# Reordering the head of an expert layer: tile 1's square and root ahead of two query moves, and its first four projection steps ahead of tile 0's last two

**Profiler page.** The page is one execution under the profiler, slowest core; times in us unless marked ns, Lnnn a source line. Parts: engine busy times, 40 slices in busy tenths (PEclk is TensorE's granted clock), DMA queues, the critical chain, the costliest instruction groups (busy, mean ns, idle before and its releaser), DMA issues.

```text
span 2355.3 us, 25054 instructions
## 1 busy us (share of the span) xinstructions
PE 2109.2 (90%) x8878; PEld 1368.1 (58%) x8878; DVE 1600.9 (68%) x3314; ACT 806.4 (34%) x1745; POOL 567.3 (24%) x611
## 2 busy tenths in 40 slices
PE   8899999999999999998788787999999987887777
PEld 6689877888888665553333333687665542333332
DVE  7688855688967477765776675556586577667755
ACT  5654454544445422222122212455232212221222
POOL 0000010000003024333333343002133333333331
PEclk9999999999999999999999899999999999998999
DMA  7188933488854579999999999854699999999997
GB/s 289 72 304 321 351 119 117 182 327 322 321 179 144 199 268 416 421 421 421 421 421 421 421 422 421 340 198 158 238 376 421 421 421 422 421 422 421 421 421 303
DMA packets 161355, 772.80 MB, mean 328 GB/s; under 512 B 12983, under 2 KB 13367, under 8 KB 89566
## 3 DMA queue, kind: packets, MB, share of 16 engines
q0 software_dynamic: 80640, 587.24, 60.5%
q1 hardware_dynamic: 80606, 184.17, 21.8%
HBM read 770.27 MB, written 1.10 MB: 327 GB/s over the span
## 4 chain that ended last, share of the span: by engine, by line
DMA 29%; PE 28%; DVE 5%; issue 2%; ACT 1%; POOL 0%; another core or an unknown queue 0%; DVEq 0%; POOLq 0%; ACTq 0%
DMA ring<-in_experts_uv_dram,experts_at 18%; PE experts_first L3179 9%; PE experts_fourth L3179 9%; DMA experts_v_slot<-in_experts_uv_dram,experts_at 6%; DMA experts_spare<-in_experts_uv_dram,experts_at 5%; PE experts_fourth L3160 2%; PE mix_sums L233 2%; PE mix_sums L235 1%; PE mix_sums L234 1%; PE experts_first L3133 1%; PE experts_second L3133 1%; DVE ring L2845 1%; PE experts_first L3160 1%; ACT experts_diagonal L3030 1%; DVE late_w_lo L228 0%
## 5 line engine op out<-in xcount | busy, mean ns | idle before, releaser
L3030 ACT ACTIVATE experts_diagonal<-ident,experts_weight 128x128 f32<-128x128 f32 x488 | 155.9, 390 | 631.9 <-DVE experts_weight L2900 622.5
L2646 POOL DMA_INDIRECT ring<-in_experts_uv_dram,experts_at x248 | 237.3, 957 | 360.0 <-PE experts_first L3179 190.7
L228 DVE TENSOR_TENSOR early_w_lo<-ring,early_w_hi 128x1024 fp32r<-128x1024 f32 x196 | 245.0, 1261 | 96.0 <-ACT early_w_hi L2296 53.7
L3179 PE MATMUL experts_first<-ring,experts_diagonal 128*128 128x512 f32 x560 | 264.1, 621 | 46.3 <-ACT experts_diagonal L3030 46.2
L3179 PE MATMUL experts_fourth<-ring,experts_diagonal 128*128 128x512 f32 x432 | 211.2, 639 | 47.9 <-ACT experts_diagonal L3030 47.9
L2845 DVE CUSTOM_DVE_ANT_0 ring<-ring,experts_third 128x1024 f32<-128x1024 f32 x140 | 170.5, 1218 | 102.4 <-DMA ring<-in_experts_uv_dram,experts_at 101.6
L3179 PEld LDWEIGHTS experts_first<-ring,experts_diagonal 128*128 128x128 f32 x560 | 108.3, 198 | 183.9 <-issue 125.7
L3179 PE MATMUL experts_fourth<-experts_v_slot,experts_diagonal 128*128 128x512 f32 x368 | 179.5, 633 | 35.3 <-ACT experts_diagonal L3030 32.9
L2845 DVE CUSTOM_DVE_ANT_0 ring<-ring,experts_second 128x1024 f32<-128x1024 f32 x108 | 131.8, 1220 | 89.6 <-DMA ring<-in_experts_uv_dram,experts_at 87.3
L3179 PEld LDWEIGHTS experts_fourth<-ring,experts_diagonal 128*128 128x128 f32 x432 | 86.4, 204 | 169.1 <-issue 110.0
L2845 DVE CUSTOM_DVE_ANT_0 experts_v_slot<-experts_v_slot,experts_second 128x1024 f32<-128x1024 f32 x92 | 112.3, 1221 | 85.0 <-DMA experts_v_slot<-in_experts_uv_dram,experts_at 85.0
(11 more groups left out here) (554 smaller groups left out, 4710.5 us busy)
## 6 DMA issues: line engine op xcount, KB each, us to landing
mlp_ada_rows<-in_ada_turned_dram POOLq DMA_DIRECT2D x48, 1024.0 KB, 8.4
ring<-in_w_in_dram SPq DMA_DIRECT2D x19, 2048.0 KB, 8.7
ring<-in_mlp_w_in_dram SPq DMA_DIRECT2D x16, 2048.0 KB, 11.4
ring<-in_mlp_w_out_dram SPq DMA_DIRECT2D x16, 2048.0 KB, 10.6
ring<-in_gla_w_in_dram SPq DMA_DIRECT2D x6, 2048.0 KB, 9.1
ring<-in_w_out_dram SPq DMA_DIRECT2D x4, 2048.0 KB, 7.8
ring<-in_w_query_dram SPq DMA_DIRECT2D x4, 2048.0 KB, 8.1
experts_v_slot<-in_w_query_dram SPq DMA_DIRECT2D x4, 2048.0 KB, 13.1
```

The lines of the kernel that those rows point to most:

```text
L228: return dve.tensor_tensor(out_lo, a, hi.bitcast(F32), ALU.subtract)
L2646: pool.indirect_dma_start(pair(i), None, rows, bass.IndirectOffsetOnAxis(ap=at[:, n, j:j + 1], axis=0)).then_inc(pair_in[slot[i]], 16)
L3030: act.activation(diagonal[:, i % TOPK, :], K.ident[:], ACT.Copy, scale=weight[:, n, i % TOPK:i % TOPK + 1]).then_inc(diagonal_ready, 1)
L3179: mm = pe.matmul(y[n // PH][:, b, :], diagonal[:, j, :], v_row(i)[:, b * HALF:(b + 1) * HALF], start=n % PH == 0 and j == 0, stop=False, s ...
```

**Old kernel.**

| what | value |
|---|---|
| median of three runs | 2363.07 us |
| lowest and highest | 2356.07 and 2363.84 us |
| span of the profiled execution | 2355.3 us |
| PE busy | 2109.2 us (90%) |
| DVE busy | 1600.9 us (68%) |
| ACT busy | 806.4 us (34%) |
| POOL busy | 567.3 us (24%) |
| HBM read | 770.27 MB, 327 GB/s over the span |

**Task.**

```python
# x: 256 x 1024, after the mixer's residual is added: x = x + g1 * (merged @ w_out)
h = rmsnorm(x, norm2_g) * (1.0 + sc2) + sh2
q = (h @ w_query).reshape(T, 8, 2, 128)                  # 8 heads, 2 halves of a key
scores = einsum("thpd,hpnd->thpn", q, sub_keys)          # 128 scores per half
top_v, top_i = top_k(scores, 16)                         # best 16 of each half
cand_v = top_v[:, :, 0, :, None] + top_v[:, :, 1, None, :]
best_v, best_pos = top_k(cand_v, 16)                     # best 16 of 256 sums: the experts
gates = softmax(best_v)
u, v = expert_u[idx], expert_v[idx]                      # rows of 1024 out of 16384
x = x + g2 * sum over heads and experts of gate * gelu(h . u) * v
```

**Modification.** The list of steps is written anew: tile 0's slices 0 to 5, tile 1's slices 0 to 3, tile 0's slices 6 and 7, tile 1's slices 4 to 7. So the first panel of w_query has served its last step when 10 steps are done instead of 12, and POOL's wait ahead of gather 10 asks for 10. DVE's choice for units 2 and 3 of tile 0, which needs slices 4 to 7, waits for 12 scores instead of 8. On ACT the second square of tile 1 and its root move ahead of the moves of queries 2 and 3 and of scores 2 and 3.

```diff
-    steps = [(c, t) for first in (0, PH) for t in range(T) for c in range(first, first + PH)]
+    FIRST_PANEL = 10
+    steps = [(c, t) for t, some in ((0, range(6)), (1, range(4)), (0, range(6, PH)), (1, range(4, PH))) for c in some]
+    steps += [(c, t) for t in range(T) for c in range(PH, 2 * PH)]
     EARLY = PH + 4
...
-        return {0: 2, 1: 4, 2: 8, 4: T * PH + 4, 6: T * PH + PH, 8: T * PH + PH}.get(n, len(steps))
+        return {0: 2, 1: 4, 2: EARLY, 4: T * PH + 4, 6: T * PH + PH, 8: T * PH + PH}.get(n, len(steps))
...
         gather(9)
-        pool.wait_ge(q_done, PH + 4)
+        pool.wait_ge(q_done, FIRST_PANEL)
         for i in range(10, ALL):
...
         square(1, 0)
+        square(1, 1)
+        spread(1)
         move_queries(2)
         move_queries(3)
         move_scores(2)
         move_scores(3)
-        square(1, 1)
-        spread(1)
         gates(0)
```

**Forecast.** The 421 GB/s gather stream was taken as the bound, its end fixed by when it last ran dry, at gather 16. Layers of -0.1 and +1.0 us put 2363.07 at 2364.0 us, likeliest range 2357 to 2367.

**Effect.** The kernel needs nearly the same time, 0.24% more.

The changed kernel takes 2366.17 us, the median of 8 runs (2362.65 to 2369.71), against 2358.97 us for the kernel before, measured beside it (8 runs, 2356.07 to 2363.84). The ratio is 1.0024, with a 95% interval of 1.0015 to 1.0033: slower by about 5.7 us (3.5 to 7.8). The two medians lie 7.2 us apart; the text goes by the ratio, which has the interval. The forecast was 2364.0 us, 0.9 us above the 2363.07 known then. Its time is close partly by luck, because the kernel before is some 4 us faster in the longer measurement than its first three runs said. The forecast difference of 0.9 us was too small by 5 us. That is what the experiments are about.

The account below looks back on a forecast made before the run.

Parts of the forecast that it names:

- The bound, and that the gain of gather 10 is not passed on: Expert layers' 421 GB/s gather stream: gather 10 comes 4.0 and 3.0 us earlier, but the hole only moves ahead of gather 12.
- Rival 3: Gather stream at gather 16: all of gather 10's advance, 4.0 and 3.0 us, is passed on; 2357.0 us, chance 0.08.
- The moved square and root: ACT and DVE, tile 1: DVE's reciprocal moves up 3.6 us, and everything following on ACT comes 1.14 us earlier.
- The moved steps: PE at step 6: waiting for tile 1's copies, it starts about 2.1 us behind the transposes; second layer's steps 1.0 us later.
- What PE does with it, first layer: PE, first layer: score(4), no longer waiting 0.99 us for ACT's move, and the transposes come 1.14 us earlier.
- The sum: Gather 16 in both layers: -0.1 us in the first and +1.0 in the second, together +0.9 us.
- the 2 us that the prediction itself named as the sign of being wrong: Gather 16: the forecast counts as wrong if it comes more than 2 us earlier or later.
- rival 2: PE's clock at step 6: the added wait brings a drop per layer, steps 2.8 us later besides; 2366.8 us, chance 0.10.
- Rival 1: PE ahead of score(3): the new order removes the stall, gaining 1.5 and 2.9 us; 2358.7 us, chance 0.12.

Follow-up runs that it names:

- twelve: The changed kernel with POOL's wait ahead of gather 10 put back from ten steps to twelve; 2363.43 us, ratio 1.0021 to the kernel before.
- act_alone: The kernel before with only ACT's new order, tile 1's square and root ahead of the moves; 2359.71 us, ratio 1.001.
- change_spaced: The changed kernel with gathers 4, 5 and 6 waiting for steps 3, 4 and 5; 2355.54 us, ratio 0.9978 to the kernel before.
- spaced: The kernel before with gathers 4, 5 and 6 waiting for steps 3, 4 and 5; 2354.03 us, ratio 0.9977.
- before_again: The kernel before, unchanged, profiled a second time; 2358.95 us, one run.
- after_again: The changed kernel, unchanged, profiled a second time; 2362.84 us, one run.
- hold2: The kernel before with gathers 2 to 9 held back until six steps are done; 2368.41 us, one run.
- gelu_before: The kernel before with unit 0's first gelu behind the tenth score move instead of the twelfth; 2358.51 us, ratio 0.9996.
- steps_alone: The changed kernel with ACT's old order put back, keeping the new steps and the wait for ten; 2362.3 us, ratio 1.0014.
- one_between: The changed kernel with tile 0's slice 6 between the transposes and tile 1's first slice, gather 10 after eleven steps; 2360.21 us, ratio 1.001.
- hold8: The changed kernel with gather 8 held back until six steps are done; 2365.21 us, one run.

**Why the prediction was right or wrong.**

**The bound, and that the gain of gather 10 is not passed on: right.** The long stretch is at 421 GB/s as before. Gather 12 waits 7.26 us instead of 3.25, gather 16 its old 4.33 us, and the hole moved from 870 to 880 us (6 us within the layer). twelve shows the same from the other side. Rival 3 (2357.0) falls by both.

**The moved square and root: right for DVE, wrong for what follows on ACT.** DVE's reciprocal of tile 1 comes at 857.00, at once behind its neighbour, where it had waited 3.58 us. Counted from the start of the layer it is 3.67 us earlier, and 3.6 were forecast. This is DVE's timeline of after:

```profile
856.94 0.14 DVE L2734 TENSOR_SCALAR experts_shift<-experts_best 128x1 f32<-128x1 f32 x1
857.00 0.15 DVE L2696 RECIPROCAL experts_rstd<-experts_std 128x1 f32<-128x1 f32 x1
```

Score(4) no longer waits for ACT there, but it comes no earlier, and in act_alone it still waits 0.34 and 1.72 us.

**The moved steps: right in mechanism and nearly in size.** The forecast put step 6 some 2.1 us behind the transposes, and it is 2.02. The new idle time before it is 0.98 and 0.99 us, released by DVE's copy, where 0.9 was forecast. In the second layer the forecast was +1.0 us, and change_spaced against spaced gives +1.00.

**The step that failed: the 1.14 us by which score(4) was to come earlier, in the part "What PE does with it, first layer".** The sum was -0.1 and +1.0 us. The first layer's -0.1 needed those 1.14 us. In the first profile of after, score(4) starts 45.21 us behind the layer's start and 44.93 before, so it is 0.28 us later: the wait ahead of it is gone, and the one ahead of score(3) has grown from 1.80 to 3.23 us. The runs show why nothing was to be had. PE's two waits, ahead of score(3) and ahead of score(4), add up to 2.8 us in five heads, however they are shared out: 1.80 + 0.99 in the first layer of before, 1.13 + 1.71 and 1.10 + 1.71 in before_again, and 2.47 + 0.34 and 1.09 + 1.72 in act_alone, where ACT's pair is already out of the way. (In the other three heads with before's order of PE they add up to 2.0 to 2.7.) spaced has ACT's old order and neither wait. So the 0.99 us ahead of score(4) were no price of the moved pair but the second part of one standstill, which goes with POOL's burst. The prediction counted them as ACT's, and took the first part, as one execution had it, for a constant.

Gather 16 came 1.13 us later instead of 0.1 earlier, and in the second layer 1.95 later instead of 1.0. Over four heads each it is 1.75 per layer, where the forecast had 0.45. In the first layer of after_again it is 4.2 us behind the first profile of before, past the 2 us that the prediction itself named as the sign of being wrong. It had also put what a measurement can tell from no change at 7 us; the interval here is some 2 us to either side.

**What else the stretch from score(2) to score(4) holds.** It takes 4.43 us where nothing is waited for (in hold2 and the spaced kernels). Without the change the six profiled heads (before, before_again, gelu_before) take 2.9 us more in the mean, the two of steps_alone 2.7, the two of act_alone 2.8, and the eight with both parts (after, after_again, twelve, one_between) 4.1 (3.1 to 6.2). Most of that difference is not standing still. Steps 4 and 5 lie in this stretch. In six of the eight heads they are longer than 1.95 us, which makes 1.1 us in the mean of the eight; without both parts this is so in one head of ten, the second layer of before, and makes 0.2 us in the mean of the first six. What is left is 2.9 us against 2.7. The granted clock is lower in these steps, as the rows at rival 2 show.

In the kernels with both parts the wait lies ahead of score(3) in one piece, 2.43 to 3.98 us; the others mostly have it in two. That one long wait brings the slower steps more often is a guess from these counts: they came behind 2.52 us in before and did not behind 2.47 in act_alone or 3.23 in after. Nor can I name what joins the two pieces. Up to score(4) act_alone and the four kernels with both parts issue the same instructions on every engine that works there, and among these four the wait is 3.23 us or more in after and after_again and 2.43 to 2.50 in twelve and one_between, whose instructions differ from those only later. The cause of this microsecond stays open, as does whether it is more than chance.

**Rival 1 (the stall goes, 2358.7): wrong here, but its doubt was the useful one.** I had noted that no row names the cause, and gave it 0.12. The stall did depend on POOL, as that rival allowed. The change didn't touch what mattered. spaced did, and won at gather 16 what this rival had counted for the second layer: 3.8 against 2.9 us.

**Rival 2 (the clock, 2366.8): its time is near the result, and the clock has a part in it, but at another step.** Step 6 takes 2.02 us in both profiles of the change, at the higher of the two levels. The granted clock in the stretches around step 6, and behind the stall of the second layer, is this in the kernel after:

```profile
865.00:867.00 2.00, 1.91 (x17) 1.94 (x18) 1.97 (x9) 0.95 (x1) 0.78 (x1) 1.00 1.00 422
1706.00:1708.00 2.00, 1.82 (x13) 1.82 (x14) 1.08 (x2) 0.40 (x2) 0.84 (x2) 0.82 1.02 430
1708.00:1710.00 2.00, 2.00 (x11) 2.00 (x11) 0.00 (x0) 1.97 (x5) 0.78 (x1) 0.50 1.01 426
1714.00:1716.00 2.00, 2.00 (x18) 2.00 (x19) 1.97 (x10) 0.82 (x1) 0.92 (x1) 1.00 1.01 426
```

It is 1.00 at both steps 6, and falls to 0.82 and then to 0.50, the 1.2 GHz level, behind the stall of 3.26 us. There steps 4 and 5 took 2.92 and 2.65 us, 1.7 more than 2 x 1.95, and before this place cost 1.4 us too. Over four heads each, these slower steps are 0.9 us a layer in the kernel after and 0.3 in the kernel before.

At step 6 itself a drop is there once in the twelve heads that have the new idle time of 0.98 or 0.99 us, in the first layer of steps_alone:

```profile
863.69 3.39 PE L3162 MATMUL experts_fourth<-experts_h2T,ring 128*128 128x128 f32 x16 [0.99 <-DVE experts_h2T L2707]
```

```profile
864.00:866.00 2.00, 2.00 (x11) 2.00 (x11) 1.97 (x12) 0.56 (x1) 0.93 (x1) 0.50 1.00 422
```

PE had stood still for 1.65 us ahead of score(4) there as well. before_again has the same at step 6 of its second layer (3.44 us, granted clock 0.50), with 1.71 us ahead of score(4) and no wait directly ahead of step 6. So the drop that this rival foresaw can happen, and no run shows that the new wait brings it. One idle time of 3.26 us lowered the clock, and one of 3.23 did not. The rule of the Trainium skill (page "TensorE: Matmul & The Clock Gate", section "Part 1: The HAM clock gate") that activity releases the throttle is not contradicted by these rows, but it decided nothing at step 6 in the two profiles of the change.

**The accounts.** Of the 5.7 us measured (3.5 to 7.8), the four heads of each kernel explain 3.5 by the profiles, 1.75 a layer: 1.0 by the wait ahead of step 6, 0.6 by the longer standstill ahead of scores (3) and (4), 0.6 by slower steps 4 and 5, less 0.4 for the one slow step 6 of before_again. The table's last column gives 2.7 for the same two pairs of profiles: the first layer takes 848.8 us in the mean of after and after_again against 846.5, and the rest 696.9 against 696.4. The other 2 us lie within the interval. The first pair of profiles has a later start of the first expert layer besides, but others with the same order have none (hold8), so I don't put it down to the change.

**What to carry to other kernels.**

Find the last transfer that meets an empty queue, and ask of each edit whether it moves that one: releasing an earlier transfer only moves the hole. Then test it by moving that one alone, because a gain there need not reach the end either (gelu_before). Price a reordered step by the wait that now stands directly behind its producer; one other step between the two (one_between) takes this price away. And don't count a stall that no row explains as a constant: take the profile twice, add up neighbouring waits before giving one of them to an engine, look at what the other engines issue at that time, and move that.

**What the runs showed of the hardware.**

**Gathers issued one behind the other hold PE up.** With six indirect gathers of 1 MB from POOL about 1.24 us apart, PE stood still 1.0 to 4.0 us, in every kernel that issues them so while the first steps run. With eight of them later (hold2) it stood still 4.00 us there. With the gathers 4 to 6 spaced 1.8 to 2.6 us apart it did not stand still, though gathers 6 to 9 follow one another again at 1.24 to 1.46 us. Where score(3) stands, the DMA engines were as busy as in the stall (shares of 1.00 and 0.99). ACT waits as well, for work of PE that the rows show as ended. This is ACT's timeline of the kernel before:

```profile
853.21 0.28 ACT L3004 ACTIVATE experts_q<-experts_first 128x128 f32<-128x128 f32 x1 [3.17 <-remote]
```

The matmuls of step 3 end at about 851.5 in the rows, but the move of their result starts only at 853.21. The ends of matmuls are modelled, and the releaser named ("remote") is none of this program's. So PE's last results, or the signal of them, seem to come late. Which part of the chip POOL's gathers and PE share at that moment is not shown by any run.

**A stall can draw a second cost, through the clock.** Behind idle times of 2 to 4 us PE's next step sometimes takes up to 3.62 us instead of 1.95 (hold2, hold8, after_again), and at other times none is longer (after, first layer, behind 3.23 us). Where it does, the granted clock goes down to 0.50. The same is seen ahead of the first expert layer: PE stands idle for 2.08 us there in all fourteen profiles, and in three of them the first 32 matmuls then take 1.6 to 1.7 us more (granted clock 0.50 at 815 to 817 us in hold8). That is the chief spread of the heads.
